# Shared expert of an MoE layer: six up products in a row, then six down products, and a new fixed order of the experts

### What is the reference?

```python
def moe(h, w_router, b_router, w_eg, w_eu, w_ed, w_sg, w_su, w_sd):
    tok = h.reshape(-1, d)
    scores = jax.nn.sigmoid(tok @ w_router)
    _, idx = lax.top_k(scores + b_router, TOP_K)
    sel = jnp.take_along_axis(scores, idx, axis=-1)
    wts = ROUTED_SCALE * sel / jnp.sum(sel, axis=-1, keepdims=True)
    gate = jnp.einsum('nk,nke->ne', wts, jax.nn.one_hot(idx, N_EXPERTS))
    ...
        a = jax.nn.silu(einsum('nd,edf->nef', tb, w_eg)) * einsum('nd,edf->nef', tb, w_eu)
        routed = einsum('nef,efd->nd', a * gb[..., None], w_ed)
    ...
    shared = (jax.nn.silu(tok @ w_sg) * (tok @ w_su)) @ w_sd
    return routed + shared
```

### What does the change do?

The up products of the shared expert run in a row, each transpose one up product behind, and the six down products after them; the transposed hidden rows of all six units are kept (`aT_shared`: four in `merged`, two in `aT`). The unit tables stand before the fifth up product instead of the fourth. The gathered rows of the first pair are transposed between the fourth and the fifth down product. Three shared down outputs are still copied by ScalarE and three by VectorE. The order of the jobs begins with a pair of kind `h`: it is the old order with one `h` taken from the end and put in front.

```diff
-PAIR_KINDS = "fhhfh" * 3 + "fhhh"
+PAIR_KINDS = "hfhhf" * 3 + "hfhh"
...
-TABLE_AFTER = 3
-TABLE_BANK = TABLE_AFTER % NBANK
+TABLE_AFTER = 4
+TABLE_BANK = (TABLE_AFTER - 1) % NBANK
...
+        aT_shared = [merged_flat[:, 4 * T + D + P * k:4 * T + D + P * k + P] for k in range(SHARED - 2)] + aT
...
+            def down(b, w, full=vfull[2:], left=None):
+                left = aT[b] if left is None else left
...
                     up(n % 2, lambda c: hT[:, c, HB * n:HB * n + HB], wg)
-                    if n == 0:
-                        wd_ = down_slot(0)
-                    else:
-                        down((n - 1) % 2, wd_, shared_full if n <= SHARED // 2 else vfull[2:])
-                    hidden(n % 2)
+                    if n > 0:
+                        hidden((n - 1) % 2, first_a_ready if n <= SHARED // 2 else a_ready)
                 release.extend([freed[sg], h_read])
-                down((SHARED - 1) % 2, wd_)
-                release.append(dfreed[0])
+                hidden((SHARED - 1) % 2)
+                wd_ = down_slot(0)
...
-                rows_gathered(0)
-                turned(0, 0)
-                turned(0, 1)
+                for n in range(SHARED):
+                    if n == SHARED - 2:
+                        rows_gathered(0)
+                        turned(0, 0)
+                        turned(0, 1)
+                    down(n % 2, wd_, shared_full if n < SHARED // 2 else vfull[2:], aT_shared[n])
+                release.append(dfreed[0])
...
-                for n in range(SHARED):
+                for n in range(SHARED + 1):
                     b = n % 2
-                    if n == TABLE_AFTER:
-                        a.next()
                     if n < SHARED // 2:
                         silus(b)
                         f(ups[b], vb[b][:, P:2 * P], ACT.Copy).then_inc(vfree[b], 1)
                         tell(ups_ready)
-                    else:
+                    elif n < SHARED:
                         silus(b).then_inc(si_ready, 1)
-                    if 0 < n <= SHARED // 2:
-                        act.wait_ge(shared_full[1 - b], 1).then_inc(shared_full[1 - b], -1)
-                        f(Ysh[:, n - 1, :], vb[3 - b][:, :], ACT.Copy).then_inc(vfree[3 - b], 1)
-                    transposed(b)
+                    if n == TABLE_AFTER:
+                        a.next()
+                    if n > 0:
+                        transposed(1 - b, aT_shared[n - 1])
+                for n in range(SHARED // 2):
+                    act.wait_ge(shared_full[n % 2], 1).then_inc(shared_full[n % 2], -1)
+                    f(Ysh[:, n, :], vb[2 + n % 2][:, :], ACT.Copy).then_inc(vfree[2 + n % 2], 1)
+                turned(0, 0)
+                turned(0, 1)
                 act.wait_ge(shared_ready, 1).then_inc(shared_ready, -1)
...
                     weighted(n % 2, 1.0)
-                    if n > SHARED // 2:
-                        out_rows((n - 1) % 2, Ysh[:, n - 1, :])
-                out_rows((SHARED - 1) % 2, Ysh[:, SHARED - 1, :])
+                for n in range(SHARED // 2, SHARED):
+                    out_rows(n % 2, Ysh[:, n, :])
```

More of the change, by code:

```diff
@@ L491, in build @@
         a_ready = sem("a_ready")
+        first_a_ready = sem("first_shared_a_ready")
         at_ready = sem("at_ready")
@@ L731, in _ @@
                     nc.gpsimd.tensor_tensor(aa[n % 2], si[n % 2], ups[n % 2], ALU.mult)
-                    pool.drain().then_inc(a_ready, 1)
+                    pool.drain().then_inc(first_a_ready, 1)
                 for b in range(2):
@@ L839, in up, with hidden @@
                 last.then_inc(hid_full[b], 1)
-            def hidden(b):
-                pe.wait_ge(a_ready, 1).then_inc(a_ready, -1)
+            def hidden(b, ready=a_ready):
+                pe.wait_ge(ready, 1).then_inc(ready, -1)
                 group(a, lambda o: trans(o, [aa[b]]))
-            def down(b, w, full=vfull[2:]):
+            def down(b, w, full=vfull[2:], left=None):
+                left = aT[b] if left is None else left
                 pe.wait_ge(at_ready, 1).then_inc(at_ready, -1)
@@ L850, in down @@
                     for k in range(2):
-                        last = mm(vb[2 + b][HB * k:HB * k + HB, :], aT[b][:, HB * i:HB * i + HB],
+                        last = mm(vb[2 + b][HB * k:HB * k + HB, :], left[:, HB * i:HB * i + HB],
                                   w[:, D * i + 512 * k:D * i + 512 * k + 512], i == 0, i == 1, i == 1)
@@ L1536, in silus, with transposed @@
                     return f(si[b], vb[b][:, 0:P], ACT.Silu)
-                def transposed(b):
-                    empty(lambda o: f(aT[b], o[:, 0:P], ACT.Copy))
+                def transposed(b, to=None):
+                    empty(lambda o: f(aT[b] if to is None else to, o[:, 0:P], ACT.Copy))
                     tell(at_ready)
```

### Where does the old version spend its time?

The page is one execution under the profiler, slowest core; times in us unless marked ns, Lnnn a source line. Parts: engine busy times, 40 slices in busy tenths (PEclk is TensorE's granted clock), DMA queues, the critical chain, the costliest instruction groups (busy, mean ns, idle before and its releaser), DMA issues. The chain is left out here.

```text
span 1787.7 us, 26274 instructions
## 1 busy us (share of the span) xinstructions
PE 1630.4 (91%) x9008; PEld 1018.6 (57%) x9008; DVE 517.8 (29%) x1309; ACT 428.7 (24%) x943; POOL 219.5 (12%) x182
## 2 busy tenths in 40 slices
PE   6999989999999887898789999899999889888887
PEld 2665556555775454455466656565558555455555
DVE  2056654311134111111142556542111511111113
ACT  3144225500131111111132342453001311111110
POOL 0003200000002122232100022000000013322220
PEclk8999999999998999999999999899999899989998
DMA  9512235443337899999982024415222479999993
GB/s 361 195 59 95 67 134 186 160 138 125 111 118 272 293 385 383 331 378 392 380 298 84 24 95 98 150 48 201 84 105 95 158 288 345 390 371 356 383 375 122
DMA packets 166113, 385.82 MB, mean 216 GB/s; under 512 B 21020, under 2 KB 58908, under 8 KB 165536
## 3 DMA queue, kind: packets, MB, share of 16 engines
q1 hardware_dynamic: 140976, 340.28, 51.5%
q0 software_dynamic: 16992, 24.96, 5.9%
q10 hardware_dynamic: 8016, 18.90, 2.8%
HBM read 372.27 MB, written 31.98 MB: 226 GB/s over the span
## 5 line engine op out<-in xcount | busy, mean ns | idle before, releaser
L784 PE MATMUL ab<-hT,slot 128*128 128x384 f32 x1344 | 452.6, 492 | 10.6 <-PEq L812 6.3
L784 PE MATMUL vb<-slot,arena 128*64 128x256 f32 x2560 | 317.0, 404 | 73.2 <-PEq L834 73.2
L784 PEld LDWEIGHTS ab<-hT,slot 128*128 128x128 f32 x1344 | 256.0, 192 | 194.1 <-issue 25.7
L784 PEld LDWEIGHTS vb<-slot,arena 128*64 128x64 f32 x2560 | 210.1, 145 | 162.1 <-issue 97.6
L686 POOL DMA_INDIRECT expert_sums<-arena,sum_index x72 | 112.9, 1568 | 373.7 <-POOLq L685 185.0
L2090 DVE SCALAR_TENSOR_TENSOR arena<-vb,unit_gate,arena 128x128 f32<-128x128 f32 x80 | 28.1, 351 | 417.5 <-DVEq L2089 417.5
L784 PE MATMUL vb<-arena 64*32 64x128 f32 (+3 forms) x888 | 103.5, 400 | 17.1 <-PEq L1046 10.5
L784 PE MATMUL ab<-slot,hT 128*128 128x384 f32 (+1 forms) x384 | 118.1, 463 | 0.0
L1536 ACT ACTIVATE arena<-vb 128x128 f32<-128x128 f32 x92 | 25.5, 278 | 373.2 <-ACTq L1535 373.2
L784 PE MATMUL vb<-nat,arena 128*64 128x512 f32 (+1 forms) x480 | 110.2, 535 | 2.9 <-PEq L848 1.5
L818 PEld LDWEIGHTS ab<-con,arena 128*128 128x128 f32 x532 | 60.1, 145 | 87.5 <-issue 86.3
(11 more groups left out here) (266 smaller groups left out, 1503.2 us busy)
## 6 DMA issues: line engine op xcount, KB each, us to landing
slot<-in_w_up SPq DMA_DIRECT2D x64, 2048.0 KB
slot<-in_w_mod SPq DMA_DIRECT2D x24, 2048.0 KB
slot<-in_w_mgate SPq DMA_DIRECT2D x32, 1024.0 KB
nat<-in_w_down SPq DMA_DIRECT2D x32, 1024.0 KB, 19.1
slot<-in_w_in SPq DMA_DIRECT2D x10, 2048.0 KB
arena<-in_w_down SPq DMA_DIRECT2D x16, 1024.0 KB, 19.1
hT<-in_w_down SPq DMA_DIRECT2D x16, 1024.0 KB, 16.9
slot<-in_w_out SPq DMA_DIRECT2D x4, 2048.0 KB
```

The lines of the kernel that those rows point to most:

```text
L784: i = nc.tensor.matmul(out, lhsT, rhs, start=start, stop=stop, skip_group_check=True)
```

### How long did it take before?

| | before |
|---|---|
| median of 3 runs | 1790.06 us (1781.86 to 1791.59) |
| profiled execution: its own time / its span | 1789.53 us / 1787.7 us |
| TensorE busy | 1630.4 us (91%) |
| mean granted clock of TensorE | 0.963 of full |
| VectorE / ScalarE / GpSimd busy | 517.8 / 428.7 / 219.5 us |
| data moved | 385.82 MB, mean 216 GB/s |

### What did the forecast say?

The prediction took the MoE stages to be bound by their weight loads, not TensorE. Removing idle load time of 6.8 + 7.9 = 14.7 us at the stages' start gave 1790 - 15 = 1775 us, range 1763 to 1787.

### Did it help?

Faster: a run takes 1.0% less time than it did.

| | before | after |
|---|---|---|
| median | 1786.84 us (1781.86 to 1791.59, 4 runs) | 1769.01 us (1766.11 to 1771.93, 4 runs) |
| ratio, 95% interval | | 0.9896 [0.9866, 0.9926] |
| profiled execution: its own time / span | 1789.53 / 1787.7 us | 1766.58 / 1764.8 us |
| TensorE busy | 1630.4 us | 1619.8 us |
| mean granted clock | 0.963 | 0.967 |

A forecast was written before the change was run, and what follows sets the result against it.

The forecast's parts named there:

- The stage is bound by its loads: MoE stage of each layer: weight loads bound it, not TensorE; DMA busy 1.04 at 386 GB/s over 660 to 700 us.
- The load of the third expert's down weights: Start of the MoE stage: this load into hT waits for the sixth down product; five down products leave its path, about 9.7 us.
- The order with a pair of two experts in front: Fifth load of up weights: with a unit of 64 rows in front it waits for one unit, so no new standstill follows.
- The sum: Start of both MoE stages: the loads' idle 6.8 and 7.9 us go, 14.7 us, kept to the stage's end.
- TensorE gains too: First routed unit: two down products cover its 3.20 us wait, and it no longer runs 5.36 instead of 3.67; 4.9 us in all.
- Something is left of the standstill: Start of the MoE stage: the fourth down load still waits for the last shared down product; no size given.
- The tables come out at most about 2 us earlier: Unit tables in the MoE stage: the work stays the same, and they come out about 2 us earlier at most.
- The way to the other side: Loop of extra units: TensorE falls behind, slots free late, loads stand still by more than they gained; 1800 us, slower 0.05.

### Why was the prediction right, and what its sum left out?

The main cause of the outcome (1786.84 to 1769.01 us, ratio 0.9896) is that the expert weight loads no longer stand still while the shared expert is finished. In each of the two MoE stages there was a hole of 9 us, 35 us after the first expert load, in which the DMA engines were busy for only 0.07 and 0.05 of the time before, and for 0.84 and 0.87 after. The two stages became 18.4 us shorter. What shows it is the kernel in which TensorE's order was kept and only the release of hT and of the shared expert's slot was moved back to the sixth down product: the hole came back (0.18 and 0.08), and its time was 0.9963 of before instead of 0.9896. The early release alone does not bring the whole: with it kept and TensorE's first routed unit late again, the time was 0.9944 of before. The whole gain takes both, and the new order of the experts brings about 5 us of it.

The steps one by one:

- The stage is bound by its loads, and time won at its start is kept to its end. Right: behind the first 77 us both kernels move 374 to 375 GB/s in the first layer and 363 in the second. The Trainium skill, "DMA: Bandwidth & Descriptors", Specifications, gives about 358 GB/s as the HBM limit of a core and 435 as the ceiling of the fabric. The measured 374 GB/s lie above the first, and single stretches of 10 us reach 412 to 417, below the second; so for this one core running alone 358 is not the bound, and the measurement decides.
- The load of the third expert's down weights, which goes into hT, waits for five down products too many, about 9.7 us. Right, and a little more: it goes out 31.1 us into the first stage instead of 42.2.
- The order with a pair of two experts in front only keeps a new standstill away. This is a term that the sum left out. There was an old standstill: with a full expert first, the fifth expert's load of up weights (the fifth up load) waited for two units and went out 58.6 us into the stage, and the 23 us behind the hole had a DMA share of 0.93 and 0.94, a dip. With the new order it goes out at 48.2 us and the share is 1.03. With the order changed alone the time was 0.9971 of before, about 5 us, and the dip went while the hole stayed. The rearranged shared expert with the old order gave 0.9924, about 14 us; the two make up the whole.
- The sum was 6.8 + 7.9 = 14.7 us, read from the idle share of two windows of 10 us. The filling of the hole by itself was 0.77 and 0.82 of 9 us, 14.3 us. That the two agree is in part luck: the hole held 16.9 us of idle time, of which the windows of 10 us showed 2.2 us less, and 2.6 us of it stayed, which the prediction named and put at nothing. A filled hole isn't the gain by itself either: with the gathered rows transposed late it was filled by 15.0 us, and the kernel gained 10.0. With the dip (0.10 and 0.09 of 23 us, 4.4 us) the hole makes 18.7, and with the windows before and between them 19.7 us of DMA time, against the measured 18.4 of the stages. The 1775 us that were forecast are 0.8% below the 1790 at hand then; by the measured ratio those become 1771.4, so the forecast fell 3.6 us short of the gain.
- TensorE gains too, 4.9 us in all, and this was not added to the sum. Right only in that it is no term of its own: with TensorE's earlier start kept but the release late, 6.6 us were gained, hardly more than the 5.2 that the order alone gives. But the other term needs it: with the release early and the gathered rows transposed late again, 10.0 us were gained and not 18.6. In the changed kernel the first routed unit starts 5.8 us and ends 7.5 us earlier in the stage. With the rows late, the fourth down load and the fifth up load went out 3.6 and 4.2 us later, because the kernel frees a buffer with its next product, and this product waited for the rows. So TensorE's start counts, at least in part, through the slots that it frees; how much of the 8.6 us the late release of one buffer took, and how much the late unit, no run shows.
- Something is left of the standstill, the fourth down load. Right: it waits for the last shared down product, which ends at 584.61, and goes out at 585.29, and the DMA share of the 9 us is 0.84, not 1.03.
- The tables come out at most about 2 us earlier. They came 2.8 us earlier (row indices written 20.4 us into the stage instead of 23.1). No experiment took that part by itself.
- The way to the other side, a standstill around the loop of extra units, did not come: over 700 to 780 us both kernels have a DMA share of 0.98. The loads dip there in both, to 0.87 to 0.94 over 730 to 760 us before and to 0.83 and 0.84 over 740 to 760 us after, 3.1 and 3.3 us in all.

### What carries over to other kernels?

Where the page of the profile shows a stage with DMA engines at nine tenths and more, look for slices at its start where they are not, and ask which buffer the next load waits for: bring the work that reads this buffer forward, even if the engine's own work doesn't get shorter. In a fixed list of jobs of unequal length behind few buffers, try the short job first, because it gives its buffer back first; here that was worth about 5 us of 1785. Look also at which instruction carries the release: here it was the next product, and where that product waited, the load waited too. To tell such a gain from the engine's own, keep the engine's order and move only the release; and then the other way round, as each of the two may need the other.

### What did the runs show of the hardware?

- The first routed unit's 32 matmuls took 5.36 us in the kernel before, behind a wait of 3.20 us, and again with the rows transposed late (3.08 us); over the 5 us around it the granted clock was 0.66 in both, between its two levels of 1.2 and 2.4 GHz (0.5 and 1.0). With the order changed alone the same unit, behind a wait of 3.19 us, took 3.67 us at a granted clock of 1.00. Nearly the same idle time cost 1.7 us in one execution and nothing in that of another kernel. The Trainium skill, "TensorE: Matmul & The Clock Gate", The HAM clock gate, says that the moment at which the clock rises at a kernel's start differs from run to run of the same kernel. These rows show a fall behind a wait, and in different kernels, so they fit with it and do not test it.
- The DMA share goes over 1 where the loads run without a gap: 1.04 at 386 GB/s over 660 to 700 us, 1.02 at 412 GB/s over 550 to 560 us, both before. Here 1.02 to 1.04, not 1.00, is what a full queue looks like, and 0.93 is already a dip of a tenth.

The rows on the clock, the first of the kernel before, the other two of the one with the order changed alone:

```profile
589.00:594.00 5.00, 4.35 (x26) 3.17 (x28) 0.00 (x0) 0.17 (x1) 0.00 (x0) 0.66 0.94 323
...
589.04 3.67 PE L784 MATMUL vb<-slot,arena 128*64 128x256 f32 x32 [3.19 <-PEq L834]
...
588.00:593.00 5.00, 3.96 (x35) 3.00 (x36) 0.00 (x0) 0.72 (x3) 0.00 (x0) 1.00 1.00 345
```
